# Second layer's expert stream: the last three positions' rows added to a token-major output, the other rows combined during the stream

### Which function is being tuned?

```python
def grouped_expert_ffn(t, eid, gate, w1, w3, w2):
    # rows sorted by expert, padded to blocks
    ...
    def one(args):
        rows, e = args
        xb = t_pad[rows]
        hb = jax.nn.silu(xb @ w1[e]) * (xb @ w3[e])
        return hb @ w2[e]
    yb = lax.map(one, (row_tok.reshape(n_blocks, BLK), blk_e)).reshape(P, D)
    yb = yb * row_gate[:, None]
    return jax.ops.segment_sum(yb, row_tok, num_segments=N + 1)[:N]

def reference(...):
    for l in range(DEPTH):
        ...
        h = rms_norm(x, norm_ffn_g[l])
        x = x + hierarchical_moe(h, moe_w_group[l], moe_b_group[l], moe_w_expert[l], moe_b_expert[l],
                                 moe_w1[l], moe_w3[l], moe_w2[l])
    return x
```

### Which lines change?

In the second layer the output is token-major in DRAM. During groups 1 and 6 TensorE flips the residual `xT` back to token-major in eight pieces, VectorE copies each to SBUF, and GpSimd writes it to the output. Rows of positions 0 to 29 are stored as before. Once those have landed, and still in the stream, GpSimd gathers each token's two rows, ScalarE and VectorE scale and add them, and four DMAs with an add on the way put them onto the output. Gates of the last two experts are set to zero for this combine. Rows of positions 30, 31 and the extra one are multiplied by their gate when they are copied from PSUM, and three indirect DMAs with an add put them straight onto their tokens' output rows; rows without a token go to 64 spare rows behind the output. The places come from small matmuls against one-hot selections. The tokens of the extra position are gathered by an indirect DMA from DRAM, where before TensorE gathered them. The block behind the stream (store of the extra rows, gathers, combine, flips, adds to `xT`, output) is gone; GpSimd waits for the transfers instead. Code for further overflow positions, which the before has too, is adapted and not shown.

```diff
-        ys_d = nc.dram_tensor("expert_rows", (NE * CAP + CAP, D), F32, kind="Internal").ap()
+        ys_d = nc.dram_tensor("expert_rows", (NE * CAP, D), F32, kind="Internal").ap()
...
+        yg_last = [[arena[:, 2048 * i + 1024 * k:2048 * i + 1024 * k + 1024] for i in range(NT - 1)]
+                   + [ahead[:, 1024 * k:1024 * k + 1024]] for k in range(2)]
+
+        def combine_scale(eng, i, done, rows=yg):
             eng.wait_ge(s_yg1[i], 16 * done)
-            eng.activation(yg[0][i], yg[0][i], ACT.Copy, scale=gate1[:, i:i + 1]).then_inc(s_cs, 1)
-
-        def combine_pair(eng, i, done):
+            eng.activation(rows[0][i], rows[0][i], ACT.Copy, scale=gate1[:, i:i + 1]).then_inc(s_cs, 1)
+
+        def combine_pair(eng, i, done, rows=yg):
             eng.wait_ge(s_cs, i + 1)
             eng.wait_ge(s_yg2[i], 16 * done)
-            eng.scalar_tensor_tensor(out=yg[0][i], in0=yg[1][i], scalar=gate2[:, i:i + 1], in1=yg[0][i],
+            eng.scalar_tensor_tensor(out=rows[0][i], in0=rows[1][i], scalar=gate2[:, i:i + 1], in1=rows[0][i],
                                      op0=ALU.mult, op1=ALU.add).then_inc(s_cb, 1)
...
+            LATE = (NE - 2, NE - 1, NE)
+            n_late = len(LATE)
+            residual = [ahead[:, 512 * z:512 * z + 512] for z in range(2)]
+            late_sel = [ahead[:, 1024 + 512 * j:1536 + 512 * j].rearrange("p (i s) -> p i s", i=NT) for j in range(n_late)]
+            late_cols = ahead[:, 2560:2560 + 9 * NT].rearrange("p (i j c) -> p i j c", i=NT, j=n_late)
+            extra_rows = ahead[:, 2048:2560]
...
-            def store_extra(eng):
-                for half in range(2):
-                    eng.dma_start(ys_d[NE * CAP:NE * CAP + CAP, 512 * half:512 * half + 512],
-                                  ysb[0][CAP * half:CAP * half + CAP, :]).then_inc(s_yx, 16)
+            h_halves = h_d.rearrange("r (a n) -> (r a) n", a=2)
+            out_halves = out_d.rearrange("r (a n) -> (r a) n", a=2)
+
+            def add_rows(eng, u, place, done):
+                return eng.indirect_dma_start(out=out_halves, out_offset=bass.IndirectOffsetOnAxis(ap=place, axis=0),
+                                              in_=ysb[u], in_offset=None, compute_op=ALU.add).then_inc(done, 16)
+
+            def gather_tokens(eng, done):
+                return eng.indirect_dma_start(out=extra_rows, out_offset=None, in_=h_halves,
+                                              in_offset=bass.IndirectOffsetOnAxis(ap=extra_token, axis=0)
+                                              ).then_inc(done, 16)
...
+            def pe_late_slots(bank, j):
+                for i in range(NT):
+                    last = nc.tensor.matmul(bank[:, 3 * j:3 * j + 3], late_sel[j][:, i, :], late_cols[:, i, j, :],
+                                            start=i == 0, stop=i == NT - 1)
+                return last
...
-                        eng.wait_ge(s_ys, NE + 3)
-                        store_extra(eng)
...
+                    def write_residual(z):
+                        if z:
+                            eng.wait_ge(s_xw, 16 * z)
+                        eng.wait_ge(s_rc, z + 1)
+                        eng.dma_start(out_d[(z // 2) * P:(z // 2 + 1) * P, 512 * (z % 2):512 * (z % 2) + 512],
+                                      residual[z % 2]).then_inc(s_xw, 16)
+
                     eng.wait_ge(s_rp, 1)
-                    for e in range(NE if FINAL else NE - 1):
+                    for e in range(NE - 2 if FINAL else NE - 1):
+                        if FINAL and (e < 2 * GE if e >= GE else False):
+                            write_residual(e - GE)
+                        if FINAL and (e < NE - GE if e >= NE - 2 * GE else False):
+                            write_residual(e - (NE - 3 * GE))
+                        if FINAL and e == NE - GE + 1:
+                            eng.wait_ge(s_lp, 1)
+                            gather_tokens(eng, s_x8)
                         eng.wait_ge(s_ys, e + 3)
                         store_valid(eng, e % 2, e)
+                    if FINAL:
+                        eng.wait_ge(s_sl, 2)
+                        eng.wait_ge(s_g, GE * GROUPS)
+                        eng.wait_ge(s_xw, 16 * 2 * NT)
+                        for u in range(2):
+                            eng.wait_ge(s_yo[u], yo_done[u] + 16 * (NE // 2 - 1))
+
+                        def add_combined(i):
+                            eng.wait_ge(s_cb, i + 1)
+                            eng.dma_start(out_d[i * P:(i + 1) * P, :], yg_last[0][i], accum_op=ALU.add).then_inc(s_ob, 16)
+                        for i in range(NT):
+                            for k in range(2):
+                                eng.indirect_dma_start(out=yg_last[k][i], out_offset=None, in_=ys_d,
+                                                       in_offset=bass.IndirectOffsetOnAxis(ap=slots_i[k][:, i:i + 1],
+                                                                                           axis=0)
+                                                       ).then_inc((s_yg1, s_yg2)[k][i], 16)
+                            if i >= 2:
+                                add_combined(i - 2)
+                        add_combined(NT - 2)
+                        add_combined(NT - 1)
+                        eng.wait_ge(s_ob, 16 * NT)
+                        for j, p in enumerate(LATE):
+                            eng.wait_ge(s_ys, p + 3)
+                            if j:
+                                eng.wait_ge(s_la, 16 * j)
+                            add_rows(eng, p % 2, late_place[j], s_la)
...
+                        if piece is not None:
+                            for k in range(4):
+                                kk = 4 * (piece % 2) + k
+                                moved = nc.tensor.transpose(b_up[u % 2][:, k * P:(k + 1) * P],
+                                                            xT[:, kk, (piece // 2) * P:(piece // 2 + 1) * P], ident[:, :])
+                            moved.then_inc(s_rf, 1)
+                        if FINAL and to_extra and u == 0:
+                            eng.wait_ge(s_ls, 1)
+                            for j in range(n_late):
+                                found = pe_late_slots(b_up[0], j)
+                            found.then_inc(s_lsl, 1)
+                        if FINAL and to_extra and u == 1:
+                            eng.wait_ge(s_x8, 16)
+                            pe_flip(b_up[1], extra_rows).then_inc(s_xf8, 1)
                         if more and not last:
                             gather(g, z, u)
                         down(g, u)
...
+                        if rows == NT - 1:
+                            combine_scale(eng, rows, DEPTH, yg_last)
                         if ahead:
                             up_out(g, u + 1)
+                        if rows == 0:
+                            for i in range(NT - 1):
+                                combine_scale(eng, i, DEPTH, yg_last)
...
+                    def late_rows_out(j):
+                        w = LATE[j] % 2
+                        eng.wait_ge(s_dn, LATE[j] + 1)
+                        if j < 2:
+                            eng.wait_ge(s_yo[w], yo_done[w] + 16 * (NE // 2 - 1))
+                        else:
+                            eng.wait_ge(s_la, 16)
+                        eng.tensor_scalar(ysb[w], b_down[w][:, :], late_info[:, j, 1:2], None,
+                                          ALU.mult).then_inc(s_ys, 1)
...
+                            eng.wait_ge(s_rf, piece + 1)
+                            if piece >= 2:
+                                eng.wait_ge(s_xw, 16 * (piece - 1))
+                            eng.tensor_copy(residual[piece % 2], b_up[u % 2][:, :]).then_inc(s_rc, 1)
...
+                    def last_group():
+                        last = GROUPS - 1
+                        gate_out(last, 0)
+                        eng.wait_ge(s_lsl, 1)
+                        v(eng.tensor_copy(small[:, 256:265], b_up[0][:, 0:9]))
+                        eng.sem_inc(s_lsc, 1)
+                        late_places(v, eng, 0).then_inc(s_lp, 1)
+                        rows_out(last, 0)
+                        gate_out(last, 1)
+                        eng.wait_ge(s_xf8, 1)
+                        extra_gain(eng, xgg[0][:, :, 0:CAP].rearrange("p (a j) s -> p j a s", a=2),
+                                   b_up[1][:, :]).then_inc(s_xg8, 1)
+                        rows_out(last, 1)
+                        gate_out(last, 2)
+                        combine_pair(eng, 0, DEPTH, yg_last)
+                        combine_pair(eng, 1, DEPTH, yg_last)
+                        late_rows_out(0)
+                        combine_pair(eng, 2, DEPTH, yg_last)
+                        gate_out(last, 3)
+                        combine_pair(eng, 3, DEPTH, yg_last)
+                        late_rows_out(1)
+                        gate_out(GROUPS, 0)
```

(153 more changed lines are left out.)

64 lines of the change are left out of this document (45 added, 19 removed).

### What did one profiled run look like?

One profiled execution on the slowest core, in us unless ns is written; L12 is line 12 of the kernel. 1 busy time (PEld: TensorE's weight loads), 2 busy tenths in 40 slices (PEclk: granted clock), 3 DMA queues, 4 the chain that ended last, 5 costly groups with the idle time before them and its releaser, 6 DMA issues. The chain is left out here.

```text
span 1932.5 us, 24274 instructions
## 1 busy us (share of the span) xinstructions
PE 1816.0 (94%) x10090; PEld 920.6 (48%) x10090; DVE 649.5 (34%) x1237; ACT 402.5 (21%) x773; POOL 169.9 (9%) x214
## 2 busy tenths in 40 slices
PE   8989999999999999998698999999999999999985
PEld 6435875455444443433343479544554444334322
DVE  7347547135411111110233575541462111111102
ACT  3121346144100000000212223431540000000001
POOL 3000000002200000000300000000040000000001
PEclk9999999999999999999899999999999999999997
DMA  9502103332999999999840110061169999999996
GB/s 370 201 1 44 23 10 131 131 131 100 395 427 428 427 427 428 430 426 427 311 180 1 33 23 13 10 254 67 72 270 409 428 427 427 427 428 428 427 428 221
DMA packets 90481, 494.70 MB, mean 256 GB/s; under 512 B 45646, under 2 KB 50510, under 8 KB 62736
## 3 DMA queue, kind: packets, MB, share of 16 engines
q1 hardware_dynamic: 82672, 475.45, 60.0%
q0 software_dynamic: 7632, 17.74, 2.6%
q10 hardware_dynamic: 80, 0.13, 0.0%
HBM read 465.34 MB, written 36.18 MB: 260 GB/s over the span
## 5 line engine op out<-in xcount | busy, mean ns | idle before, releaser
L2069 PE MATMUL bank<-ring,hT 128*64 128x512 f32 x2048 | 467.4, 599 | 35.9 <-DMA ring<-in_we 30.1
L2069 PEld LDWEIGHTS bank<-ring,hT 128*64 128x64 f32 x2048 | 140.1, 137 | 312.5 <-issue 250.6
L2077 PE MATMUL bank<-ring,arena 128*64 128x512 f32 x1040 | 238.4, 600 | 13.2 <-DMA ring<-in_we 11.2
L1037 PE MATMUL bank<-hT,ring 128*128 128x512 f32 (+1 forms) x576 | 249.9, 593 | 0.0
L1037 PEld LDWEIGHTS bank<-hT,ring 128*128 128x128 f32 (+1 forms) x576 | 107.9, 188 | 138.3 <-issue 137.0
L2054 PE MATMUL bank<-shift_in,arena 128*128 128x256 bf16 (+1 forms) x1440 | 159.9, 268 | 0.0
L2054 PEld LDWEIGHTS bank<-shift_in,arena 128*128 128x128 bf16 x1440 | 129.9, 98 | 62.6 <-issue 48.7
L2122 DVE TENSOR_TENSOR hT<-bank,colp 128x512 f32<-128x512 f32 (+1 forms) x68 | 45.2, 668 | 338.8 <-PE bank L2054 327.3
L2458 ACT ACTIVATE arena<-bank 128x256 f32<-128x256 f32 x65 | 25.0, 384 | 610.9 <-PE bank L2040 610.9
L2077 PEld LDWEIGHTS bank<-ring,arena 128*64 128x64 f32 x1040 | 71.4, 137 | 147.0 <-issue 128.9
L2087 POOL DMA_INDIRECT expert_rows<-arena,row_places x63 | 62.2, 987 | 850.2 <-DVE arena L2599 808.6
(11 more groups left out here) (489 smaller groups left out, 2009.5 us busy)
## 6 DMA issues: line engine op xcount, KB each, us to landing
ring<-in_we SPq DMA_DIRECT2D x193, 2048.0 KB, 23.1
ring<-in_w_in SPq DMA_DIRECT2D x6, 2048.0 KB, 19.9
expert_rows<-ring SPq DMA_DIRECT2D x1, 8448.0 KB, 25.8
ring<-in_w_out SPq DMA_DIRECT2D x4, 2048.0 KB, 9.8
ring<-in_wm SPq DMA_DIRECT2D x2, 2048.0 KB, 8.3
ring<-in_w_in SPq DMA_DIRECT2D x2, 1920.0 KB, 16.5
ring<-in_w_in SPq DMA_DIRECT2D x2, 1664.0 KB, 27.8
ring<-in_w_in SPq DMA_DIRECT2D x2, 1152.0 KB, 29.7
```

The costliest lines, as they stand in the source:

```text
L1037: last = nc.tensor.matmul(B[n % 4][0:w, :], ins_units[unit][:, k, u0:u0 + w], hT[:, k, :], start=k == 0, stop=k == KD - 1)
L2069: last = nc.tensor.matmul(bank[CAP * j:CAP * j + CAP, :], x[:, k, :], ahead_w[4 * j + k] if third else up_w(u, j, k), start=k == 0, stop=k ...
L2077: last = nc.tensor.matmul(bank[CAP * half:CAP * half + CAP, :], hid[u][:, m, :], down_w(slot, m, half), start=m == 0, stop=m == HM - 1)
```

### How long did it take before?

| | |
|---|---|
| time, median of 3 runs | 1933.89 us (1933.35 to 1938.01) |
| profiled execution, its span | 1932.5 us |
| PE busy | 1816.0 us (94%) |
| DVE, ACT, POOL busy | 649.5, 402.5, 169.9 us |
| DMA packets | 90481, 494.70 MB, mean 256 GB/s |
| expert weight loads | 193 of 2048 KB, median 23.1 us to landing |

### Faster or slower?

Change in run time: +0.56%.

| | before | changed |
|---|---|---|
| median of 4 runs | 1934.11 us (1933.35 to 1938.01) | 1944.99 us (1941.95 to 1947.71) |
| span of the profiled execution | 1932.5 us | 1945.9 us |

The changed kernel is slower: ratio 1.0056, 95% interval 1.0039 to 1.0074, or 10.9 us by the medians.

What follows compares the result with a forecast made beforehand. The weight stream, with DMA engines full at 428 GB/s, was taken as the bound. 27.8 us off, 19.6 us of delay, about 5 and 4 us for additions on: about no change, 1935 us, range 1922 to 1947.

Steps and rivals of the forecast that it cites:

- What bounds the stream: End of second layer, 1750 to 1780 us: weight stream bounds, DMA engines fully busy at 428 GB/s, TensorE busy 28.11 of 30 us.
- 27.8 us removed behind the last rows: After last rows at 1904.70 us: store, eight gathers, combine, flips and output up to 1932.5 go away, 27.8 us off.
- The added 8.4 MB delay the stream by 19.6 us: Weight stream: residual writes 2.1 MB, gathers 4.2, accumulating writes 2.1, at 428 GB/s, delay it by 19.6 us.
- The last rows ready near 1924: End of the stream: weights end near 1913 us, last position's rows ready near 1924 us.
- About 5 us for the last addition and 4 us for the queue of additions: Behind last rows: 1 us issue plus some 4 us read and write; 4 us for late gathers and additions awaiting one another.
- the additions run one behind the other after the stream: 1947 us: Strongest way to slower: accumulating transfers take DMA engines twice as long, additions queue after the stream; 1947 us, slower chance 0.31.
- TensorE's slack: TensorE beside the stream: eight groups of four transposes added, 0.6 us each, extra position's gather lost; neither exceeds its slack.

### Why the prediction held in its range and missed in its size

The prediction was about no change, 1935 us, with 1922 to 1947 as the range; the measured time is 1944.99 us, slower by 10.9 us, near the upper end.

**Main cause of the measured outcome.** The end now hangs on a chain of dependent transfers on GpSimd's software queue: store of position 29's rows, gathers, four combined additions, three row additions, each kind waiting for the one before. That chain took 64.9 us from the store of position 29, against 66.2 us before for the rest of the stream, the last rows and the whole combine; it began 10.6 us later. With the three row additions left out the kernel took 1929.3 us, 15.7 less, but only 4.0 below the kernel before; with the combine left out and the row additions kept, 1918.8 us, 26.2 less and 14.5 below the kernel before. With the same transfers in the same order as plain writes it took 1935.4 us, 9.6 less. So the gain was lost because the row additions stand behind the whole combine, and because each of the seven transfers at the end reads and adds.

**What bounds the stream: right.** Under the weights the DMA share stayed 1.01 at 428 GB/s.

**"27.8 us removed behind the last rows": half right.** The old tail is gone, but a new one of 20 us stands in its place: the last position's matmuls ended near 1926 us, the fourth combined addition landed at 1927.8, and 18.1 us followed to the end at 1945.9. Before, 28.5 us lay between the last matmul and the end. So 8.6 us were won there.

**"The added 8.4 MB delay the stream by 19.6 us": wrong, too large.** The weights ended some 8 us later, measured from the first store of the layer's stream. The residual writes cost what their bytes say: the store of position 28 was 5.4 us later than before (412.2 us after the first store, against 406.8), and 2.1 MB at 428 GB/s are 4.9 us. The combine, the other 6.3 MB, hardly delayed the weights: with it left out they still came at 457.9 us, against 458 to 460 with it and 451 to 453 in the kernel before. Its first six gathers were issued from 1890.8 to 1897.1 us, with the weights ending near 1908, and by 1907 us the software queue had moved only 1.6 MB since 1889 (0.40 and 1.24 MB); the fourth combined addition was issued at 1920.8. So most of the combine's bytes moved behind the stream instead of in it.

**"The last rows ready near 1924": near, by luck.** Measured from the first store, the last matmuls ended at 476.9 us, against 459.1 before: 17.8 us later where the prediction had 19.6. But only some 8 of these are weights. TensorE also stood idle for 15.3 us before the down of position 31, because VectorE waited 23.6 us for the gathers of the combine before it made that position's gate. The 17.8 us later and the 8.6 us won behind them make the 9.2 us by which the stretch from the first store to the end grew.

**The late start of the chain was not priced in full.** Measured from the first store, the store of position 29's rows came at 432.0 us instead of 421.4. Of these 10.6 us, 5.4 had come by the store of position 28; the other 5.2 came with the gather of the extra position's tokens. It took 10.0 us to land under the stream, and TensorE waited 4.1 us for it. Then TensorE ran the flip and the down of position 29 in 1.12 and 5.8 us where 0.66 and 3.65 are usual: the granted clock was 0.50, which is 1.2 GHz, from 1872 to 1878 us, right behind the idle time, and 1.00 from 1880 to 1890. With that gather left out position 29's rows came 5.4 us earlier and the kernel took 1942.0 us, 3.0 less by the medians, which is not clear of the noise.

**"About 5 us for the last addition and 4 us for the queue of additions": the term that was mis-sized.** From the end of the last position's matmuls to the end of the kernel it took 20 us, not 9. The 5 us for one addition came out (4.7 to 5.1 us from the start of GpSimd's instruction to landing, of which 1.6 are GpSimd's). The 4 us for the queue did not: three of them had to come after the four combined ones and after each other, every 5.5 to 5.8 us. Made plain writes in the same order, they landed in 2.7 to 2.8 us and the kernel took 1935.4 us, 9.6 less: nearly 10 us of the tail are the read and add. The Trainium skill, page "DMA: Bandwidth & Descriptors", section "Anatomy of one DMA — SWDGE (gpsimd) path", fits a software-queue transfer by about 2.0 us plus its bytes at 436 GB/s, which is 2.6 us for these 256 KB, an estimate by that page. The plain write, 2.7 to 2.8 us, agrees with it, and the accumulating one at 4.7 to 5.1 us does not: here the measurement decides, and such a transfer has to be priced apart.

**The rival that was named, "the additions run one behind the other after the stream: 1947 us", is what happened**, within 2 us. It was given as the strongest way to slower, with the condition that an addition takes the DMA engines twice as long. That held and more: the three row additions took 6.0 us of all the DMA engines for 0.79 MB, the same rows as plain writes 2.1 us; and with only combined additions in flight, from 1920 to 1924 us, the engines were full at some 200 GB/s (211 and 188 in two windows of 2 us), where the weights moved 428. The 1947 us were not worked out from terms, so that the number fits so closely is partly luck.

**TensorE's slack: right for the added transposes, wrong for the extra position.** The transposes cost nothing to be seen beyond the bytes of the residual (5.4 us against 4.9); they were not tried alone. The gather that replaced TensorE's own made it wait, as said. TensorE's long wait at the end did not count: with the silu and gate of position 31 put ahead of the combine, its down came 12.8 us earlier, measured from the first store, and the kernel took 1946.8 us, no less than before the edit.

**Small beside these:** the last two gathers stood behind a combined addition that was not ready, for 11.5 us. With all gathers issued first the kernel took 1941.8 us; counted from the first store the gain was 2.1 us, and the intervals overlap. What an order with the row additions ahead of the combined ones would give was not tried.

### What carries over to other kernels?

Work that is moved under a saturated stream is not hidden by that: ask when its transfers can be issued, what share they get there, and what has to wait for them at the end. For a chain on one queue, add up for every link behind the last result the time from the start of its issue to landing, and the gap up to the next; three dependent additions of 256 KB took 18 us to the end here, where the whole old tail had been 27.8. And compare traces from a common event: here single executions differed by up to 5.6 us ahead of the part that was changed.

### What did the runs show of the hardware?

A transfer with an add to DRAM took 4.7 to 5.1 us to landing for 128 scattered rows of 2 KB on an idle queue, a plain write of the same 2.7 to 2.8, and GpSimd 1.54 to 1.61 us of issue against 0.97 to 1.02. (The time to landing counts from the start of GpSimd's instruction.) The add costs latency even where the DMA engines are idle, and it costs the engines too: three such transfers, 0.79 MB, took 33.4% of them for 18 us, and 16.9% for 12.2 us as plain writes, nearly three times as much with the add. The last of the four direct additions of 512 KB took 7.1 us to landing, and 2.9 us as a plain write.

Gathers of 128 rows of 4 KB from DRAM, issued by GpSimd while the weights were still streaming, took up to 16.2 us to land in the changed kernel, and 21.8 us where more of the stream was left; in the kernel before, with the weights gone, 4.4 to 6.7. The Trainium skill, page "DMA: Bandwidth & Descriptors", section "Queues, rings and completion order", says that each DMA engine takes turns between its queues packet by packet. The trace agrees in kind: from 1897 to 1899 us, with six gathers waiting, both queues moved packets, 43 and 50, and since the weights' packets are larger the weights kept 75.2% of the DMA engines' time and the gathers had 24.8%. The turns were not always even: from 1903 to 1904 us it was 17 packets of the weights and 42 of the gathers. The lines from 1897 to 1899 us (packets, MB, share of the DMA engines):

```profile
q1 hardware_dynamic: 43, 0.64, 75.2%
q0 software_dynamic: 50, 0.20, 24.8%
```
